# Two blocks in float32 on one core: plain feed-forward products as pairs of matmuls, reordered ends of the convolution feed-forward, and weight splits that move

### What is the reference?

```python
D_MODEL, SEQ, DEPTH, D_FF, CONV_WIDTH = 1024, 256, 2, 2816, 3

def conv_ffn(x, w_up, conv_w, conv_b, w_down):
    h = x @ w_up
    C = h.shape[-1]
    h = lax.conv_general_dilated(h, conv_w[:, None, :].astype(h.dtype), window_strides=(1,),
                                 padding=[(CONV_WIDTH - 1, 0)],
                                 dimension_numbers=('NWC', 'WIO', 'NWC'),
                                 feature_group_count=C) + conv_b
    gate, up = jnp.split(h, 2, axis=-1)
    return (jax.nn.silu(gate) * up) @ w_down

def swiglu(n, w_gate, w_up, w_down):
    return (jax.nn.silu(n @ w_gate) * (n @ w_up)) @ w_down

# first block, in each of two layers: h = h + mixer(norm(h)); h = h + conv_ffn(norm(h), ...)
# second block, in each of two layers: h = h + 0.5 * norm(swiglu(norm(h), ...)); h = h + norm(mixer(norm(h)));
#                                      h = h + 0.5 * norm(swiglu(norm(h), ...))
```

### What does the change do?

The plain feed-forwards keep x_hi and x_lo side by side in one tile, `x_both`. A gate or up slice is now two matmuls: the high weight by both halves (512 columns, a whole bank) and the low weight by x_hi (256 columns, first half of the bank). ScalarE copies the second half of the bank to SBUF (`half`), VectorE adds the first half to it, and multiplies by the row scale or the gate in an instruction of its own; the third low part of a pass is made ahead of the product with the gate. At the end of a convolution feed-forward the square root's table load comes behind the last high part of the hidden rows, and only one of three low parts of the next stage's weights is made there; the others, and at the plain ends the second of two, are made later, around the next turn of the rows. In mla three high parts of query weights are each made one query earlier. The key stage `kv` keeps its code; one low part of its first chunks is made between the feed-forward's end and its turn of the rows.

```diff
@@ -181,8 +181,8 @@
         raw = sb("raw", [P, RING, CHUNK])
         w_hi = sb("w_hi", [P, RING, CHUNK], F32R)
         w_lo = sb("w_lo", [P, RING, CHUNK], F32R)
-        x_hi = sb("x_hi", [P, KT, L], F32R)
-        x_lo = sb("x_lo", [P, KT, L], F32R)
+        x_both = sb("x_both", [P, KT, 2, L], F32R)
+        x_hi, x_lo = x_both[:, :, 0, :], x_both[:, :, 1, :]
         h_hi = sb("h_hi", [P, 2, L], F32R)
         h_lo = sb("h_lo", [P, 2, L], F32R)
         kc_hi = sb("kc_hi", [P, 2, L], F32R)
@@ -407,6 +407,18 @@
 
         V_BANKS = ((0, 1, 6, 7), (2, 3, 4, 5))
 
+        def feat_pair(pe, o, c0, x_wait=None):
+
+            s = c0 % RING
+            whi, wlo = wv(s, KT)
+            for k in range(KT):
+                if x_wait is not None:
+                    pe.wait_ge(*x_tiles("x_lo_done", x_wait, k + 1))
+                pe.matmul(o, whi[:, k, :], x_both[:, k, :, :].rearrange("p a l -> p (a l)"), start=k == 0, stop=False,
+                          skip_group_check=True)
+                last = pe.matmul(o[:, 0:L], wlo[:, k, :], x_hi[:, k, :], start=False, stop=k == KT - 1, skip_group_check=True)
+            return last
+
         def tok_rows(pe, banks, c0, k, K):
 
             s = c0 % RING
@@ -611,13 +623,12 @@
             c0 = start[FN[f]]
             n_ = FN[f]
             conv = f < 2
-            gate_read, up_read = ("gate_read", "up_read") if conv else ("plain_gs", "hid")
 
             def up_part(i, n, i0):
 
                 par = i0 % 2
                 c = tile_chunk(c0, i0)
-                for what, read in enumerate((gate_read, up_read)):
+                for what, read in enumerate(("gate_read", "up_read")):
                     pe.wait_ge(lo_done, c + what + 1 + RING * n)
                     if f == 4 and i0 == 0:
                         if what == 0:
@@ -626,8 +637,11 @@
                             pe.wait_ge(S("kv_rin"), 1)
                     if i0 >= 2:
                         pe.wait_ge(*tile(read, f, i - 1))
-                    mm = feat_tile(pe, ps[:, 2 * par + what, 0:L], c + what,
-                                   x_wait=n_ if i0 == 0 and what == 0 else None)
+                    xw = n_ if i0 == 0 and what == 0 else None
+                    if conv:
+                        mm = feat_tile(pe, ps[:, 2 * par + what, 0:L], c + what, x_wait=xw)
+                    else:
+                        mm = feat_pair(pe, ps[:, 2 * par + what, :], c + what, x_wait=xw)
                     mm.then_inc(used, 1)
 
...
@@ -681,28 +695,46 @@
                 act.wait_ge(*tile("hid", f, i + 1))
                 nc.scalar.activation(h_hi[:, par, :], hid[:, par, :], ACT.Copy).then_inc(S("hid_hi"), 1)
 
-            def it(i, n, i0):
+            def half(i, n, i0, what, dst, read, done):
+
+                act.wait_ge(used, tile_chunk(c0, i0) + what + 1 + RING * n)
+                if i0 > 0:
+                    act.wait_ge(*tile(read, f, i))
+                nc.scalar.activation(dst[:, :], ps[:, 2 * (i0 % 2) + what, L:2 * L], ACT.Copy).then_inc(S(done), 1)
+
+            def plain_it(i, n, i0):
                 par = i0 % 2
                 c = tile_chunk(c0, i0) + HI_AHEAD
                 split_hi(act, c, n)
-                if conv:
-                    act.wait_ge(*tile("gate_read", f, i + 1))
-                    if i0 > 0:
-                        act.wait_ge(*tile("silu", f, i))
-                    nc.scalar.activation(ga[:, :], gs[:, par, :], ACT.Identity, scale=conv_col(2, f, i),
-                                         bias=conv_col("b", f, i)).then_inc(S("gate_tap"), 1)
-                    if i0 > 0:
-                        high(i - 1, 1 - par)
-                act.wait_ge(*tile("conv_gs" if conv else "plain_gs", f, i + 1))
-                nc.scalar.activation(sl[:, par, :], ga[:, :] if conv else gs[:, par, :],
-                                     ACT.Silu).then_inc(S("silu"), 1)
+                half(i, n, i0, 0, us, "gate_read", "gate_tap")
                 split_hi(act, c + 1, n)
-                if conv:
-                    act.wait_ge(*tile("up_read", f, i + 1))
-                    nc.scalar.activation(ua[:, :], us[:, :], ACT.Identity, scale=conv_col(2, f, NF + i),
-                                         bias=conv_col("b", f, NF + i)).then_inc(S("up_tap"), 1)
-                elif i0 > 0:
+                act.wait_ge(*tile("plain_gs", f, i + 1))
+                nc.scalar.activation(sl[:, par, :], gs[:, par, :], ACT.Silu).then_inc(S("silu"), 1)
+                if i0 > 0:
                     high(i - 1, 1 - par)
+                half(i, n, i0, 1, ua, "up_read", "up_tap")
+                if i0 > 1:
+                    split_hi(act, c + 2, n)
+
+            def it(i, n, i0):
+                if not conv:
+                    return plain_it(i, n, i0)
+                par = i0 % 2
+                c = tile_chunk(c0, i0) + HI_AHEAD
+                split_hi(act, c, n)
+                act.wait_ge(*tile("gate_read", f, i + 1))
+                if i0 > 0:
+                    act.wait_ge(*tile("silu", f, i))
+                nc.scalar.activation(ga[:, :], gs[:, par, :], ACT.Identity, scale=conv_col(2, f, i),
+                                     bias=conv_col("b", f, i)).then_inc(S("gate_tap"), 1)
+                if i0 > 0:
+                    high(i - 1, 1 - par)
+                act.wait_ge(*tile("conv_gs", f, i + 1))
+                nc.scalar.activation(sl[:, par, :], ga[:, :], ACT.Silu).then_inc(S("silu"), 1)
+                split_hi(act, c + 1, n)
+                act.wait_ge(*tile("up_read", f, i + 1))
+                nc.scalar.activation(ua[:, :], us[:, :], ACT.Identity, scale=conv_col(2, f, NF + i),
+                                     bias=conv_col("b", f, NF + i)).then_inc(S("up_tap"), 1)
                 if i0 > 1:
                     split_hi(act, c + 2, n)
 
@@ -722,9 +754,12 @@
                 for j in range(2):
                     act.wait_ge(S("kc_n"), j + 1)
                     nc.scalar.activation(kc_hi[:, j, :], cA[:, j, :], ACT.Copy, scale=vcol("kv_a_norm_g_2", j)).then_inc(S("kc_hi"), 1)
-            root_table(act)
+            if not conv:
+                root_table(act)
             act.wait_ge(used, c0 + 64)
             high(21, 1)
+            if conv:
+                root_table(act)
             for c in (64, 65):
                 split_hi(act, c0 + c + HI_AHEAD)
 
@@ -806,18 +841,22 @@
                 c = tile_chunk(c0, i0)
                 gate_at = c + 1 + RING * n
                 split_lo(dve, c + AHEAD, n)
-                dve.wait_ge(used, gate_at)
-                nc.vector.tensor_tensor(gs[:, par, :], ps[:, 2 * par, 0:L], R[:, :], ALU.mult).then_inc(S("plain_gs"), 1)
+                dve.wait_ge(*tile("gate_tap", f, i + 1))
+                nc.vector.tensor_tensor(gs[:, par, :], ps[:, 2 * par, 0:L], us[:, :], ALU.add).then_inc(S("gate_read"), 1)
                 split_lo(dve, c + 1 + AHEAD, n)
+                dve.wait_ge(*tile("gate_read", f, i + 1))
+                nc.vector.tensor_tensor(gs[:, par, :], gs[:, par, :], R[:, :], ALU.mult).then_inc(S("plain_gs"), 1)
+                if i0 > 1:
+                    split_lo(dve, c + 2 + AHEAD, n)
                 dve.wait_ge(*tile("silu", f, i + 1))
                 nc.vector.tensor_tensor(ga[:, :], sl[:, par, :], R[:, :], ALU.mult).then_inc(S("plain_step"), 1)
-                if i0 > 1:
-                    split_lo(dve, c + 2 + AHEAD, n)
                 if i0 > 0:
                     low(dve, f, i, 1 - par)
+                dve.wait_ge(*tile("up_tap", f, i + 1))
+                nc.vector.tensor_tensor(hid[:, par, :], ps[:, 2 * par + 1, 0:L], ua[:, :], ALU.add).then_inc(S("up_read"), 1)
                 dve.wait_ge(S("plain_step"), i + 1 + NF * (f - 2))
-                dve.wait_ge(used, gate_at + 1)
-                nc.vector.tensor_tensor(hid[:, par, :], ps[:, 2 * par + 1, 0:L], ga[:, :], ALU.mult).then_inc(S("hid"), 1)
+                dve.wait_ge(*tile("up_read", f, i + 1))
+                nc.vector.tensor_tensor(hid[:, par, :], hid[:, par, :], ga[:, :], ALU.mult).then_inc(S("hid"), 1)
 
             for i in range(3):
                 it(i, 0, i)
@@ -845,8 +884,7 @@
             (conv_dve if f < 2 else plain_dve)(dve, f)
             dve.wait_ge(used, start[FN[f]] + 64)
             low(dve, f, NF, 1)
-            for c in (63, 64, 65) if f < 2 else (64, 65):
-                split_lo(dve, start[FN[f]] + c + AHEAD)
+            split_lo(dve, start[FN[f]] + (63 if f < 2 else 64) + AHEAD)
 
...
@@ -1599,6 +1637,7 @@
         def dsa_dve(dve):
             c0 = start["dsa"]
             dve_turned(dve, "ds", lambda j: ("attn_norm", 8 + j))
+            split_lo(dve, c0 + 2)
             dve_roots(dve, "ds")
             dve_spread(dve, "ds")
             nc.vector.tensor_scalar(sc, r_tok[:, :], -(64 ** -0.5), None, ALU.mult).then_inc(S("ds_sc"), 1)
...
@@ -2089,10 +2128,12 @@
```

(12 more changed lines are left out.)

### Where does the old version spend its time?

The page is one execution under the profiler, slowest core; times in us unless marked ns, Lnnn a source line. Parts: engine busy times, 40 slices in busy tenths (PEclk is TensorE's granted clock), DMA queues, the critical chain, the costliest instruction groups (busy, mean ns, idle before and its releaser), DMA issues.

```text
span 1693.3 us, 32499 instructions
## 1 busy us (share of the span) xinstructions
PE 1641.9 (97%) x12057; PEld 1515.5 (89%) x12057; DVE 1132.0 (67%) x1884; ACT 893.4 (53%) x1436; POOL 70.9 (4%) x76
## 2 busy tenths in 40 slices
PE   8999999998999998999999999999999999999998
PEld 8898999987899997999979879999899998789997
DVE  5768877777677777555666866555855568565555
ACT  7365655564565556444565454444734456564443
POOL 4000000000000000000000000000090000000000
PEclk9999999998999999999999999999999999999999
DMA  9446666664356666666565647666556665346662
GB/s 269 139 125 192 195 186 186 180 140 111 109 169 184 185 186 215 206 186 185 176 208 151 199 125 211 186 186 186 172 176 186 186 181 167 100 134 186 186 186 77
DMA packets 393610, 292.72 MB, mean 173 GB/s; under 512 B 33419, under 2 KB 365476, under 8 KB 393152
## 3 DMA queue, kind: packets, MB, share of 16 engines
q1 hardware_dynamic: 390448, 280.83, 57.0%
q0 software_dynamic: 2944, 10.80, 1.8%
q10 hardware_dynamic: 144, 0.07, 0.0%
HBM read 290.59 MB, written 1.07 MB: 172 GB/s over the span
## 4 chain that ended last, share of the span: by engine, by line
PE 90%; DVE 6%; ACT 2%; issue 1%; DMA 0%; SPq 0%; DVEq 0%; ACTq 0%
PE ps L393 28%; PE ps L394 28%; PE ps L395 28%; DVE w_lo L384 1%; DVE SQ L565 1%; DVE H L572 1%; PE ps L921 0%; PE ps L458 0%; PE ps L2039 0%; DVE x_lo L504 0%; ACT x_hi L471 0%; DMA H<-in_x 0%; DVE A L1626 0%; DVE A L1618 0%; PE ps L2038 0%
## 5 line engine op out<-in xcount | busy, mean ns | idle before, releaser
L393 PE MATMUL ps<-x_hi,w_hi 128*128 128x256 f32 x2656 | 756.3, 285 | 6.9 <-DVE x_lo L504 3.4
L394 PE MATMUL ps<-x_hi,w_lo 128*128 128x256 f32 x2656 | 751.7, 283 | 0.0
L395 PE MATMUL ps<-x_lo,w_hi 128*128 128x256 f32 x2656 | 751.6, 283 | 0.0
L384 DVE TENSOR_TENSOR w_lo<-raw,w_hi 128x1024 fp32r<-128x1024 f32 x532 | 645.5, 1217 | 33.1 <-ACT w_hi L377 32.6
L377 ACT ACTIVATE w_hi<-raw 128x1024 fp32r<-128x1024 f32 x532 | 542.8, 1046 | 69.2 <-PE ps L395 62.3
L393 PEld LDWEIGHTS ps<-x_hi,w_hi 128*128 128x128 f32 x2656 | 509.3, 192 | 16.8 <-issue 8.9
L394 PEld LDWEIGHTS ps<-x_hi,w_lo 128*128 128x128 f32 x2656 | 509.5, 192 | 4.6
L395 PEld LDWEIGHTS ps<-x_lo,w_hi 128*128 128x128 f32 x2656 | 509.3, 192 | 0.0
L697 ACT ACTIVATE sl<-gs 128x256 f32<-128x256 f32 x88 | 36.8, 418 | 398.5 <-DVE gs L810 398.5
L810 DVE TENSOR_TENSOR gs<-ps,R 128x256 f32<-128x256 f32 x88 | 37.3, 423 | 275.8 <-PE ps L395 275.8
L393 PE MATMUL ps<-w_hi,h_hi 128*128 128x512 f32 x528 | 207.3, 393 | 2.6 <-DVE h_lo L734 2.1
(11 more groups left out here) (304 smaller groups left out, 1329.4 us busy)
## 6 DMA issues: line engine op xcount, KB each, us to landing
raw<-in_ffn_w_up SPq DMA_DIRECT2D x176, 512.0 KB, 3.8
raw<-in_ffn_w_down SPq DMA_DIRECT2D x132, 512.0 KB, 4.5
raw<-in_ffn_w_gate SPq DMA_DIRECT2D x88, 512.0 KB, 4.7
raw<-in_hgrn_w_in SPq DMA_DIRECT2D x32, 512.0 KB, 5.6
raw<-in_gmlp_w_in SPq DMA_DIRECT2D x32, 512.0 KB, 4.3
raw<-in_gmlp_w_out SPq DMA_DIRECT2D x16, 512.0 KB, 4.4
raw<-in_hgrn_w_out SPq DMA_DIRECT2D x8, 512.0 KB, 3.5
raw<-in_dsa_w_in SPq DMA_DIRECT2D x16, 256.0 KB, 4.8
```

Of the source, the lines that this page charges most:

```text
L384: nc.vector.tensor_tensor(w_lo[:, s, :], raw[:, s, :], w_hi[:, s, :].bitcast(F32), ALU.subtract)\
L393: pe.matmul(o, whi, xhi, start=first, stop=False, skip_group_check=not group)
L394: pe.matmul(o, wlo, xhi, start=False, stop=False, skip_group_check=not group)
L395: return pe.matmul(o, whi, xlo, start=False, stop=last, skip_group_check=not group)
```

### What were the times without the change?

| | |
|---|---|
| median of three runs | 1697.5 us |
| the profiled execution's own time | 1695.54 us |
| its span in the trace | 1693.3 us |
| TensorE matmuls busy | 1641.9 us, 97% |
| VectorE busy | 1132.0 us, 67% |
| ScalarE busy | 893.4 us, 53% |
| mean granted TensorE clock | 0.993 |
| chain that ended last | PE 90%, DVE 6%, ACT 2%, issue 1% |
| the three lines of `mm3` on that chain | 28% each |
| HBM over the span | 172 GB/s |

### What was expected?

TensorE was taken to bound the kernel where the change acts, busy throughout the plain feed-forwards. Pairs 15.5, convolution ends 6.7 and plain ends 1 us sum to 23.2 us, so 1697.5 - 23.2 = 1674.3 us; range 1665 to 1686 us.

### What happened to the run time?

The kernel needs nearly the same time, 0.37% less.

The changed kernel took 1691.08 us in the median of 8 runs (1687.26 to 1696.18), the kernel before 1698.03 us beside it: ratio 0.9963, interval 0.9947 to 0.9979, 6.3 us less. Timed again later, in 12 runs, it took 1689.54 us against 1696.46 us, ratio 0.9955 (0.9939 to 0.9971), 7.6 us less. Gains in us are worked out from the ratios throughout; a ratio is not exactly the quotient of the two medians, which differ by 7.0 and 6.9 us here. The changed kernel is faster, by about a third of what was forecast.

What follows compares the result with a forecast made beforehand.

Steps and rivals of the forecast that it cites:

- the price of the pair: Plain feed-forward products: 0.349 us for one 512 and one 256 matmul against 0.360 us, 15.5 us over 1408 slices.
- no new wait would come: Plain passes: about 0.42 us more each on ScalarE and VectorE fits the gaps of an 8.5 us pass; no new wait.
- the strongest way to slower: Longer PSUM hand-over holds banks or hidden rows back, 0.4 us in each of 88 tiles, 35 us, about 1709 us; slower 0.03.
- The convolution ends: Ends of the two convolution feed-forwards: 2.5 us for the first, 3.2 and about 1 us half clock for the second, 6.7 us.
- The wait ahead of the turn of the rows: At the convolution end, rows come about 3 us earlier, so the wait of 4.76 us should shrink to about 2.6 us.
- the extra 1 us: Second convolution end: about 1 us of half-clock time counted as gain beside the 3.2 us.
- The low parts taken from the plain ends: Two plain ends with a split on the chain: 0.5 us gained at each, 1 us.
- The earlier query split: Moved attention split: counted as zero.
- the case that wide matmuls save nothing: Plain products: if 512 columns save nothing in this direction, the kernel ends at 1690 us, still faster by 0.45%.

### Why was the prediction wrong?

The forecast was 1674 us (1665 to 1686), 23.2 us less than before; 1691.1 us were measured, 6.3 us less than before, and 7.6 us less in the repetition with more runs. The direction was right, and both changes gain in the way that was forecast: a product slice of two matmuls takes less than one of three, and the convolution feed-forwards end earlier. The steps that failed are the price of the pair, the statement that no new wait would come, and three small terms.

**The main cause of what was measured** is the pair of matmuls in the plain products. It shortens the gate and up product of a tile from 5.75 to 5.64 us in every full pass, 10.1 us over 88 tiles. With the pairs alone the kernel was 5.4 us faster (ratio 0.9968, 0.9955 to 0.9981), since ffn4, the third of the four plain feed-forwards, gave some back; with the reordered ends and moved splits alone it was 1.9 us faster (0.9989, 0.9978 to 1.0001, so that no change is not ruled out), since mla, the latent attention, gave some back. Together these are 7.3 us, which agrees with the 6.3 and 7.6 us measured for both.

**The pair's price was too low.** A slice is the product with 128 rows of a weight. I took a matmul of 256 columns at 0.120 us and one of 512 at 0.229 us, each from a row of its like, and added them to 0.349 us, a gain of 0.011 us on 1408 slices, 15.5 us. The pair took 0.3525 us, a gain of 0.0072 us, 10.1 us. It is not the wide matmul in this direction: with every matmul of the product 512 columns wide they lay 0.2266 us apart. Among their like the two widths differ by 0.2266 - 0.1199 = 0.1067 us, which is 256 columns at 2.4 GHz; beside its columns (0.1067 and 0.2133 us) each costs about 0.013 us. But alternating, the two cost 0.0325 us together instead of 0.0265. So about half of what a saved matmul gives was lost to the change of widths: the narrow matmul started 0.236 us behind the wide one in place of 0.2266. What in TensorE causes that, no run here shows. The Trainium skill (TensorE: Matmul & The Clock Gate, Back-to-back issue gap) gives an isolated gap at full clock of columns / 2.4 GHz plus 2.5 ns. This trace differs, with 13 ns in these float32 matmuls, each with a weight load of its own, and the measurement decides; by the page's figure 1408 matmuls fewer would have been worth 3.5 us, an estimate.

**"No new wait" failed in ffn4.** I compared VectorE's work with the length of a pass, 8.5 us. In the full passes that held: each took 5.64 + 2.74 = 8.38 us without a wait of TensorE's, and the loss of 0.4 us a tile that I had named as the strongest way to slower did not come. But ffn4 carries an extra instruction for the key norm, which VectorE makes behind the third tile, and the added instructions delayed it: TensorE's wait rose from 0.52 to 1.85 us. At that stage's last tile another 0.7 us came for the last low part of the hidden rows. Half clock followed the wait of 1.85 us in each of the three traces that have it. In the windows from just before it the granted clock was 0.72 with the pairs alone and 1.00 with the wait cut to 0.98 us. Where this happened the wait cost about 3 us of the 10.1, its own 1.3 and 1.5 of half clock. That the longer wait is what brings the half clock is likely and not shown: another wait of 2.04 us, in mla, was followed by it in four of eight traces, so three of three can be chance.

**The convolution ends were nearly right.** 2.5 us were forecast for the first and 2.4 came (ffn0 from 192.9 to 190.5 us), of which 0.5 us went again in a wait for the low parts of the turned rows, the rows as TensorE has transposed them for the next stage. For the second I had 3.2 us, and 1 us more for half-clock time that would go; 2.6 us came (ffn1 from 196.2 to 193.6 us). The wait ahead of the turn of the rows fell from 4.76 to 2.89 us as expected, 2.6 had been the forecast. But the clock still fell behind this wait in both traces of the changed kernel, and stayed up in that of the kernel without the pairs, so the extra 1 us was no term to count on.

**Moves that were counted as harmless or as gains.** The low parts taken from the plain ends were to give 0.5 us at two ends; TensorE's idle time fell by about 0.1 us at each (0.62 to 0.48 us at ffn2's end), and the wait of 1.02 us behind it stayed. The low part moved behind the turn in mla was given no term at all, and it is one that TensorE needs as soon as the values are done: a new wait of 1.97 us. With this part back at the end of ffn4 and the key norm's instruction two places earlier, both waits went or shrank, nothing took their place, and the kernel took 1687.6 us, ratio 0.993 to before. The earlier query split left no mark: with the other new waits gone, mla took 95.7 us as before.

**The sum with measured terms:** 10.1 for the pairs, less 2.0 for the waits that they bring in ffn4 and about 1.5 for the half clock there; 5.0 for the convolution ends less 0.5; 0.2 at the two plain ends; less 2.0 for mla: 9.3 us. Of the 13.9 us that are missing from the forecast, 5.4 are the price of the pair, 3.5 the waits and the half clock in ffn4, 2.2 the convolution ends, 2.0 the wait in mla and 0.8 the plain ends. The time showed 6.3 us (3.6 to 9.0) and 7.6 us (4.9 to 10.3), so 2 to 3 us remain, about as much as these intervals leave open. Half clock is the likely place for them: the clocks of the kernel before went from 0.988 to 0.992 over 12 executions, which is 7 us of TensorE. Whether the change also lowers the mean clock a little (0.9886 and 0.9894 against 0.9896 to 0.9901) stays open.

That the measured 1691 us stand beside the 1690 us that I had named for the case that wide matmuls save nothing is coincidence: they did save 10.1 us, and the losses of 5.5 us in ffn4 and mla and the 3.0 us less at the ends of the stages made up for most of it.

### What carries over to other kernels?

Read what an operation costs in the mixture that it will stand in: a wide and a narrow matmul in turn took 6 ns more together than they do among their like, about half of the 13 ns that a saved matmul gives. A count of matmuls saved is not yet a time. When instructions are added to an engine with free time, or work is moved to a later place on it, do not compare sums per pass; go to the passes that carry something extra and to the first consumer of each moved result, since there two added instructions or one moved split became a wait of nearly 2 us. Compare profiled executions stage by stage, and profile the kernel before twice, for both the ends and single stages differ by luck of the clock.

### What was not expected of the hardware?

TensorE's granted clock fell to half, 1.2 GHz, behind waits of 1.85 to 4.8 us, in some executions and not in others. It also did so with no single wait above 1.02 us: at the turn of the rows ahead of kv, where waits of 0.5 to 0.6, 1.02 and 0.7 to 1.0 us stand close together, in three of the eight traces, one of them of the kernel before. So the length of one wait does not decide it. In gmlp, the gated mixer, both kernels wait 2.4 us at the same place, and half clock followed in four of the eight traces. The windows of the kernel before, from within that wait, and of the changed kernel, from its end:

```profile
948.00:954.00 6.00, 3.89 (x22) 1.00 0.83 268
```

```profile
947.00:953.00 6.00, 5.18 (x19) 0.58 0.96 302
```

One stayed at 2.4 GHz, the other worked mostly at 1.2 GHz, and the stage took 153.6 us in one and 155.8 us in the other, though this part of the program is not touched by the change. The Trainium skill (TensorE: Matmul & The Clock Gate, Part 1: The HAM clock gate) states that activity is watched on a schedule that the kernel's start does not reset. By that rule equal waits may end either way, and the traces agree: the changed kernel itself took 155.8 us for that stage in one profile and 153.5 us in the next.
